# Memory keys and values computed among the tiles of x in the projections, and a routing stage in f32r

**Profile.** One profiled execution on the slowest core, in us unless ns is written; L12 is line 12 of the kernel. 1 busy time (PEld: TensorE's weight loads), 2 busy tenths in 40 slices (PEclk: granted clock), 3 DMA queues, 4 the chain that ended last, 5 costly groups with the idle time before them and its releaser, 6 DMA issues. The chain is left out here.

```text
span 2747.2 us, 40535 instructions
## 1 busy us (share of the span) xinstructions
PE 2514.8 (92%) x13520; PEld 2085.5 (76%) x13521; DVE 1785.7 (65%) x2491; ACT 1529.1 (56%) x2052; POOL 328.7 (12%) x325
## 2 busy tenths in 40 slices
PE   5999799959989895799999999999999999999993
PEld 4888655538876584578888898799789889978782
DVE  3231388653313426478788878888787887888884
ACT  4111488733123423266677766766776667677774
POOL 0000144300000002100101111111101101111110
PEclk9999899969999995699999999999999999999996
DMA  5111000016220132488899888988997898889894
GB/s 161 47 59 49 1 1 1 1 54 199 77 69 1 64 123 90 156 251 290 253 314 307 271 284 265 349 261 256 307 308 252 252 319 243 260 281 333 287 325 169
DMA packets 362309, 521.31 MB, mean 190 GB/s; under 512 B 13569, under 2 KB 306433, under 8 KB 362210
## 3 DMA queue, kind: packets, MB, share of 16 engines
q1 hardware_dynamic: 351058, 481.36, 52.9%
q0 software_dynamic: 11184, 39.07, 6.0%
HBM read 483.29 MB, written 37.10 MB: 189 GB/s over the span
## 5 line engine op out<-in xcount | busy, mean ns | idle before, releaser
L1535 ACT CAST first_w_hi<-w_raw 128x2048 fp32r<-128x2048 f32 x256 | 518.7, 2049 | 51.1 <-PE ps L1936 50.8
L1898 PE MATMUL ps<-e_x_parts,first_w_hi 128*128 128x320 f32 x1824 | 476.8, 348 | 0.0
L1898 PEld LDWEIGHTS ps<-e_x_parts,first_w_hi 128*128 128x128 f32 x1824 | 344.4, 189 | 0.2
L1541 DVE TENSOR_TENSOR e_more_lo<-w_raw,first_w_hi 128x2048 fp32r<-128x2048 f32 x130 | 297.1, 2286 | 0.0
L1541 DVE TENSOR_TENSOR e_more_lo<-e_more_raw,e_more_hi 128x2048 fp32r<-128x2048 f32 x129 | 294.5, 2283 | 1.4 <-ACT e_more_hi L1535 1.4
L1541 DVE TENSOR_TENSOR first_w_lo<-w_raw,first_w_hi 128x2048 fp32r<-128x2048 f32 x128 | 292.7, 2286 | 0.0
L1896 PE MATMUL ps<-e_x_parts,first_w_lo 128*128 128x160 f32 x1216 | 291.3, 240 | 1.2 <-DVE e_x_parts L1566 1.2
L1535 ACT CAST e_more_hi<-e_more_raw 128x2048 fp32r<-128x2048 f32 x130 | 255.1, 1972 | 61.5 <-PE ps L1936 53.4
L1896 PE MATMUL ps<-e_x_parts,e_more_lo 128*128 128x160 f32 x1216 | 288.2, 237 | 0.0
L1896 PEld LDWEIGHTS ps<-e_x_parts,first_w_lo 128*128 128x128 f32 x1216 | 234.3, 193 | 1.6 <-issue 1.6
L1896 PEld LDWEIGHTS ps<-e_x_parts,e_more_lo 128*128 128x128 f32 x1216 | 232.0, 191 | 0.0
(11 more groups left out here) (341 smaller groups left out, 5719.9 us busy)
## 6 DMA issues: line engine op xcount, KB each, us to landing
w_raw<-in_w_gate_up_dram SPq DMA_DIRECT2D x196, 1024.0 KB, 5.8
e_more_raw<-in_w_gate_up_dram SPq DMA_DIRECT2D x66, 1024.0 KB, 5.4
w_raw<-in_w_down_dram SPq DMA_DIRECT2D x64, 1024.0 KB, 6.0
e_more_raw<-in_w_down_dram SPq DMA_DIRECT2D x64, 1024.0 KB, 5.8
w_raw<-in_w_in_dram SPq DMA_DIRECT2D x12, 1024.0 KB, 5.3
w_raw<-in_w_xkv_dram SPq DMA_DIRECT2D x8, 1024.0 KB, 5.4
mix_y<-in_x_dram SPq DMA_DIRECT2D x8, 512.0 KB, 4.6
w_raw<-in_w_out_dram SPq DMA_DIRECT2D x4, 1024.0 KB, 5.1
```

Source lines behind the costliest of these rows:

```text
L1535: nc.scalar.copy(dst, src).then_inc(hi_done, 1)
L1541: nc.vector.tensor_tensor(dst, src, hi.bitcast(f32), ALU.subtract).then_inc(lo_done, 1)
L1898: last = nc.tensor.matmul(bank, w_hi[s][:, tile], xp[:, kk, :], start=False, stop=(kk == KT - 1), skip_group_check=True)
```

**Old kernel.**

- median of three runs: 2750.07 us (2750.06 to 2750.94)
- profiled execution, its own time: 2749.06 us
- span of its profile: 2747.2 us
- PE busy: 2514.8 us (92%)
- DVE busy: 1785.7 us (65%)
- ACT busy: 1529.1 us (56%)
- mean granted TensorE clock: 0.953 of full
- moved by DMA: 521.31 MB, 190 GB/s

**Task.**

```python
h = rms_norm(x, g_mix)
u, gate_b, gate_c, q, k, v = jnp.split(h @ w_in, splits, axis=-1)      # 12 units of 1024 x 256 weights
x = x + concat(conv part, stick-breaking attention) @ w_out
h = rms_norm(x, g_xattn)
m = rms_norm(mem, g_mem)                                              # 256 memory tokens
kv = (m @ w_xkv).reshape(bsz, n_mem, 2, XA_HEADS, XA_HEAD_DIM)        # 8 units; needs nothing of x
x = x + softmax_attention(h @ w_xq, kv[:, :, 0], kv[:, :, 1]) @ w_xo
h = rms_norm(x, g_ffn)
top_val, top_idx = lax.top_k(h @ w_router + b_router, 4)              # 32 experts, 4 per token
gates = jax.nn.softmax(top_val)
# tokens are sorted by expert; for every expert: clamped SwiGLU of h @ w_gate_up[e] + b_gate_up[e],
# @ w_down[e] + b_down[e], times the gate, added to x
out = rms_norm(x, g_final)
```

**Change tried.** There are two parts. First, the stage `stage_memory` is gone: the projections now treat the two tiles of `mem` as tiles 0 and 1 and the eight tiles of x as 2 to 9, and they begin with the eight units of `w_xkv`; one tile of x is normalised and turned in each of these units. Keys and values are kept in `k.q` for the time, stored to DRAM, and loaded in the residual stage. Second, the best four logits of a tile are picked in the residual stage; the routing stage has fewer and wider VectorE steps, writes the fields of the items earlier, uses f32r matmuls with the gate in two parts, gathers the first rows of the experts itself, and keeps the biases as two f32r parts in place of three bf16 parts; the low parts of the first weights are all made in the expert stage.

```diff
@@ stage_projections
+        groups = [(n, "mk" if n < KV // 2 else "mv", m, 0) for n in range(KV) for m in range(2)]
@@ sync
+                rows(0)
+                sp.dma_start(mem_gain, gain_row(g_mem)).then_inc(mem_g_in, 16)
+                rows(1)
+                k.ring.load(sp, 0)
+                k.ring.load(sp, 1)
+                sp.dma_start(gain, gain_row(g_mix)).then_inc(g_in, 16)
...
+                for t in range(4, TILES):
+                    k.ring.load(sp, t)
+                    rows(t)
...
+                sp.wait_ge(ev_act, GKV)
+                sp.dma_start(k.mk_dram, mk).then_inc(kv_stored, 16)
+                sp.dma_start(k.mv_dram, mv).then_inc(kv_stored, 16)
@@ scalar
-                for t in range(TT + 1):
-                    if t < TT:
-                        norm.act_stats(act, t)
-                    if t:
-                        norm.act_hi(act, t - 1)
-                    if t == TT // 2:
-                        k.ring.hi(act, 0, w_hi[:, 0, :])
+                norm.act_stats(act, 0)
+                norm.act_stats(act, 1)
+                norm.act_hi(act, 0)
+                norm.act_hi(act, 1)
+                k.ring.hi(act, 0, w_hi[:, 0, :])
+                norm.act_stats(act, 2)
                 k.ring.hi(act, 1, w_hi[:, 1, :])
+                for n in range(UNITS):
+                    if n < KV:
+                        if n + 3 < TILES:
+                            norm.act_stats(act, n + 3)
+                        if n + 2 < TILES - MT:
+                            norm.act_hi(act, n + 2)
@@ tensor
-                for t in range(TT // 2):
+                for t in range(MT):
                     norm.pe_turn(pe, t)
-                pe.wait_ge(norm.lo_done, TT)
+                pe.wait_ge(norm.lo_done, 2 * MT)
                 for g, (n, kind, f, th) in enumerate(groups):
+                    if 0 < n < KV and groups[g - 1][0] != n:
+                        norm.pe_turn(pe, n + 1)
@@ stage_residual
+                if router is None:
+                    sp.dma_start(k.mk[:, :, :], k.mk_dram).then_inc(kv_in, 16)
+                    sp.dma_start(k.mv[:, :, :], k.mv_dram).then_inc(kv_in, 16)
...
+                    if router is not None and t >= 3:
+                        pick(t - 3)
@@ stage_routing
-                step(V.memset(fields[:, :], 0.0))
-                for t in range(TT):
-                    step(V.max(best[:, t, :], k.logits[:, t, :]))
-                    step(V.max_index(besti[:, t, :], best[:, t, :], k.logits[:, t, :]))
...
-                for t in range(TT):
-                    step(V.tensor_tensor(base[:, t + 1, :], base[:, t, :], total[:, t, :], ALU.add))
+                step(V.tensor_tensor_scan(base[:, :, :].rearrange("p e t -> p (e t)"),
+                                          keep_sum[:, :, :].rearrange("p e t -> p (e t)"), total, 0.0, ALU.mult, ALU.add))
...
+                    for p, value in enumerate((tokid[:, q4], gate_hi[:, q4].bitcast(f32), gate_lo[:, q4])):
+                        last = V.tensor_tensor(worth[:, q4, p, :], in_item[:, q4, :], bc(value, narrow, 2), ALU.mult)
...
-                for u in range(SOME_LO):
-                    split_lo(u)
@@ gpsimd
+                for b, n_at in ((0, BLOCK), (1, REST)):
+                    pool.wait_ge(v, marks[f"rows{b}"])
+                    nc.gpsimd.indirect_dma_start(
+                        out=k.xg[0:n_at, b, :], out_offset=None, in_=k.h_rows,
+                        in_offset=bass.IndirectOffsetOnAxis(ap=k.rows[0:n_at, 0, b:b + 1], axis=0)
+                    ).then_inc(k.x_first, 16)
@@ tensor
-                    for b, at in ((0, slice(0, BLOCK)), (1, slice(BLOCK, CAP))):
-                        last = nc.tensor.matmul(ps[0:at.stop - at.start, 2 + b, 0:2 * ITEMS], in_off[:, q, at],
+                    for b, at in ((0, slice(0, BLOCK)), (1, slice(REST, CAP))):
+                        last = nc.tensor.matmul(ps[:, 2 + b, 0:3 * ITEMS], in_off[:, q, at],
@@ stage_experts, vector
-                dve.sem_inc(lo_done, SOME_LO)
-                for u in range(SOME_LO, RAW + 1):
-                    split_lo(dve, 0, u)
+                split_lo(dve, 0, 0)
                 for q in range(4):
                     x_lo_part(dve, 0, q)
+                for u in range(1, RAW + 1):
+                    split_lo(dve, 0, u)
```

More of the change, by code:

```diff
@@ L239, in x_ready, with parts @@
             eng.wait_ge(x_in[t % 2], 16 * (t // 2 + 1))
[L241 to L244, removed]
+            if t == MT:
+                eng.wait_ge(g_in, 16)
+        def parts(t):
+            at = SEQ - MEM + t * P if t < MT else (t - MT) * P
+            return slice(at, at + P)
+        norm = RowNorm(nc, ctx, "p", lambda t: xt[t % 2], x_ready, lambda t: mem_gain if t < MT else gain,
+                       lambda e: e.wait_ge(mem_g_in, 16), k.ident, k.eps, [ps[:, b, :] for b in range(2)],
+                       lambda t, q: (k.act_hi[:, 4 * q:4 * q + 4, parts(t)], k.act_lo[:, 4 * q:4 * q + 4, parts(t)]),
+                       scratch=scratch, tiles=TILES)
         kinds = ["u", "u", "c", "c", "b", "b", "q", "q", "k", "k", "v", "v"]
-        groups = []
-        for n, kind in enumerate(kinds):
+        groups = [(n, "mk" if n < KV // 2 else "mv", m, 0) for n in range(KV) for m in range(2)]
+        GKV = len(groups)
+        for n, kind in enumerate(kinds, KV):
             if kind == "v":
@@ L264, in stage_projections @@
             index[(kind, f, th)] = g
-        unit_end = [max(g for g, x_ in enumerate(groups) if x_[0] == n) + 1 for n in range(12)]
+        unit_end = [max(g for g, x_ in enumerate(groups) if x_[0] == n) + 1 for n in range(UNITS)]
         sem_of = {"act": ev_act, "dve": ev_dve}
@@ L275, in _, with rows @@
             def _(sp):
-                sp.dma_start(gain, gain_row(g_mix)).then_inc(g_in, 16)
-                for t in range(TT):
+                def rows(t):
                     if t >= 2:
@@ L280, in _ @@
                         sp.wait_ge(norm.sumsq_done, t - 1)
[L281 to L289, removed]
-                    k.ring.load(sp, n)
+                    source = mem[0, t * P:(t + 1) * P, :] if t < MT else x[0, (t - MT) * P:(t - MT + 1) * P, :]
+                    sp.dma_start(xt[t % 2], source).then_inc(x_in[t % 2], 16)
+                rows(0)
[4 more added lines that the diff above has]
+                sp.dma_start(gain, gain_row(g_mix)).then_inc(g_in, 16)
+                rows(2)
+                rows(3)
+                k.ring.load(sp, 2)
+                k.ring.load(sp, 3)
+                for j in range(3):
+                    with nc.allow_non_contiguous_dma(reason="512 taps a row, once"):
+                        sp.dma_start(wc[:, j, :], w_conv[0, j, :].rearrange("(f p) -> p f", p=P)).then_inc(wc_in, 16)
+                for t in range(4, TILES):
+                    k.ring.load(sp, t)
+                    rows(t)
+                for n in range(TILES, KV + 5):
+                    k.ring.load(sp, n)
+                sp.wait_ge(ev_act, GKV)
+                sp.dma_start(k.mk_dram, mk).then_inc(kv_stored, 16)
+                sp.dma_start(k.mv_dram, mv).then_inc(kv_stored, 16)
+                for n in range(KV + 5, UNITS + RAW):
+                    k.ring.load(sp, n)
+                sp.wait_ge(kv_stored, 32)
                 sp.wait_ge(wc_in, 48)
@@ L325, in _ @@
             def _(dve):
[L326 to L332, removed]
+                norm.dve_rows(dve, 0)
+                norm.dve_rows(dve, 1)
+                norm.dve_lo(dve, 0)
+                norm.dve_lo(dve, 1)
+                k.ring.lo(dve, 0, w_hi[:, 0, :], w_lo[:, 0, :])
+                norm.dve_rows(dve, 2)
                 k.ring.lo(dve, 1, w_hi[:, 1, :], w_lo[:, 1, :])
-                dve.wait_ge(wc_in, 48)
                 g = steps = 0
-                for n in range(12):
+                for n in range(UNITS):
+                    if n < KV:
+                        if n + 3 < TILES:
+                            norm.dve_rows(dve, n + 3)
+                        if n + 2 < TILES - MT:
+                            norm.dve_lo(dve, n + 2)
+                    elif n == KV:
+                        norm.dve_lo(dve, TILES - 2)
+                        norm.dve_lo(dve, TILES - 1)
+                        dve.wait_ge(wc_in, 48)
                     while g < len(groups) and groups[g][0] == n:
@@ L390, in _ @@
                     for kk in range(KT):
-                        if kind == "v":
+                        if kind == "mk":
+                            out, m, tok = ps[:, 2 + g % BK, 0:MEM], slice(f * P, (f + 1) * P), slice(SEQ - MEM, SEQ)
+                            last = mm3(nc, out, wh[:, kk, m], wl[:, kk, m], k.act_hi[:, kk, tok],
+                                       k.act_lo[:, kk, tok], kk == 0, kk == KT - 1)
+                        elif kind == "mv":
+                            out, tok = ps[:, 2 + g % BK, 0:256], parts(f)
```

(110 more changed lines are left out.)

293 lines of the change are left out of this document (145 added, 148 removed).

**Predicted.** Up to the routing TensorE was taken to set the end, inside it VectorE and then fp32 matmuls. From 2750 us, minus 30 for the front and minus 31 for the routing gave 2689 us, range 2672 to 2710.

**Effect.** New time over old: 0.9709, so faster.

| | before | after |
|---|---|---|
| median | 2750.09 us | 2670.29 us (2669.98 to 2670.86, 4 runs) |
| ratio | | 0.9709, 95% interval 0.9693 to 0.9726 |
| span of the profile | 2747.2 us | 2668.2 us |
| mean granted clock | 0.953 | 0.966 |

The change gains 79.8 us; 61 were forecast, and the time lies 1.7 us under the range.

A forecast was written before the change was run, and what follows sets the result against it.

The forecast's parts named there:

- The front: Memory stage and projections: the memory stage goes, its work returns in the projections at plus 38 us; net minus 30.
- the 68 us of the dropped stage: Memory stage: it goes whole, 67.8 us from its first issue to the next stage's.
- The first memory matmul: Start of the projections: estimated at 22 us, after two tiles and one weight split.
- the first unit: Projections, first 1024 x 256 memory weights: 8 us at the low clock.
- the other seven: Projections, remaining memory units: about 7.2 us each, for 48 matmuls and one turn (a tile's transposition on TensorE).
- The split chain: Memory units in the projections: a chain of splits about as long as a unit's 48 matmuls and one turn.
- the third group of x: Projections, third set of 24 matmuls making one result for x: starts near 93 us instead of 55, plus 38.
- The routing up to the first x parts: Routing stage: the last x part, at 1145.7 us before, should come near 1110, minus 36.
- the old wait of 18.7 us: Routing: VectorE waited on fp32 matmuls until 1125; as single-pass f32r they should keep up, done near 1091.
- The first expert item: After the routing: four weight splits of 2.3 us follow the x parts on VectorE and delay this item, plus 5.
- The expert loop: Experts: keeps its work; 2 MB of stores and 2 MB of loads fit in idle DMA.
- The slower case: Memory units: TensorE starved, low clock, 16 us each, routing still matmul-bound: about 2762 us; chance of slower 0.03.

**Why the prediction was wrong: both parts gain, but three terms were mis-sized and fp32 was only half of a cause.**

**The main cause.** The gain of 79.8 us has two independent halves. With the memory keys and values moved and nothing else, the kernel took 2712.2 us (minus 37.8); with the routing and expert part and nothing else, 2708.1 us (minus 41.9); the sum is 79.7. In the first half the memory matmuls fill the time in which TensorE had waited for tiles of x: with the tiles of x made after the memory units instead of among them, 27.7 us were lost again, and TensorE stood idle for 17 us that are busy in the new kernel. In the second half the largest piece is the end of a slow stretch of 64 fp32 matmuls that make the lists of rows and gates: every second of them had a stationary tile of 32 columns, and widening that tile to 128 columns in the kernel before, and nothing else, took 20.2 us off. Another 5.2 us of this half are an idle stretch of TensorE that is gone from the expert loop, and its cause is open.

**The front, forecast minus 30, measured minus 38.0 between the starts of the residual stage.** The mechanism (the memory stage goes, its matmuls fill idle time in the projections) and the 68 us of the dropped stage were right. The step that failed is the size of what the projections gain in time, forecast as 38 us and measured as 30.0. The first memory matmul was put at 22 us and came at 20.2; the first unit was put at 8 us and took 7.4; the other seven at 7.2 each and took 6.62, seven times 0.6. The split chain of ScalarE and VectorE was taken to be as long as the matmuls, and it is shorter: TensorE was busy for all of the 39.8 us between 34.6 and 74.4, VectorE for 27.8 of them and ScalarE for 26.8. So the third group of x began at 85.9 and not at 93. Another 1.4 us come from the start of that group, which ran at the low clock for 3 us in the old kernel and runs at full clock in the new one. Against that, the old group had been read as starting at 55 us, and it started at 54.0. These three add up to 7.5 of the 8 us.

**The routing up to the first x parts, forecast minus 36, measured minus 36.7.** The size was right and one reason was not. From the stage's start to the last x part it took 92.4 us before and 55.7 after; the largest piece, from VectorE's last product to the lists, went from 27.9 to 5.0. The forecast gave that piece to the change of the list matmuls from fp32 to f32r. The step that failed is the cause it named for the old wait of 18.7 us. With the type put back to fp32, and with it the whole gate in place of its two parts, the stage took 0.2 us longer up to the lists: the wait for the matmuls grew by 3.6 us, and the VectorE steps without the split of the gate were 3.4 shorter. The kernel took 5.9 us more, 7.0 by the profiles, of which 1.9 had come before the routing and 5.1 lie at another place (see the expert loop below). What had made the old matmuls slow is fp32 together with a stationary tile of 32 columns beside one of 128: the same 128 instructions took 39.5 us that way and 17.2 with both tiles at 128. The edit of the tile in the old kernel confirms it: the matmuls took 17.7 us, and the wait of 18.7 was gone. f32r cures it as well: with the 32-column tile back in the new kernel, in f32r, it took 2671.5 us, 1.2 more. As the change made both edits, the forecast got its size with one of two sufficient cures; that it was not hurt by the wrong cause is luck. Each of the two edits hides what the other is worth, so neither "type" nor "width" has a price of its own in the new kernel. The other pieces are read from the traces and were not taken apart by runs: 10.1 us from the VectorE steps up to the last product; 4.3 from there to the lists beyond what the wide tile gave (9.3 us with it alone, 5.0 now), as the fields of the items and two weight splits no longer stand between; and 3.6 from the lists to the x parts, with the gather started early and against it the bias and first weight split ahead of the x parts.

**The first expert item, forecast plus 5, measured nothing.** The forecast had four weight splits of 2.3 us on VectorE behind the x parts hold up the first item. From the last x part to the x parts of the next item it took 41.4 us before and 41.2 after, by these rows of VectorE, before and after:

```profile
1187.08 0.88 DVE L1566 TENSOR_TENSOR e_x_parts<-ps,e_x_parts 128x320 fp32r<-128x320 f32 x2
```

```profile
1113.42 0.88 DVE L1554 TENSOR_TENSOR e_x_parts<-ps,e_x_parts 128x320 fp32r<-128x320 f32 x2
```

The step that failed is the overlap: the splits fit under the first two units, and TensorE waited for none of them between 1072.5 and 1129 us. It comes out of the routing at the low clock, and its first unit, 32 matmuls from 1072.5 us on of which the first 26 are 0.24 us apart, takes 7.0 us, about as long as three splits (6.9).

**The expert loop, forecast as unchanged, measured minus 5.2.** This step failed for one place of it. The old kernel stood still for 3.35 us on TensorE ahead of its first item of one block, with nothing in the profile that it waited for, and then ran over 3 us at half clock; the new one goes through. The gap stayed when only the memory part was made, it was gone when only the routing part was made, it stayed in the kernel before with the wide tile, and it came back (3.25 us) when the new kernel's lists were put back to fp32, an edit that leaves the experts' code as it is. So it is not the experts' own change that removes it. In the old kernel the stretch of the gap, 1203 to 1208 us, holds one packet on each of two queues of the kind "instruction" (queue, kind: packets, MB, share):

```profile
q8 instruction: 1, 0.02, 1.7%
q14 instruction: 1, 0.01, 1.3%
```

Such packets alone tell nothing, as the new kernel has one on each queue at the same place and no gap. But over 7 us from about 1 us before the last matmul of the item ahead, q8 carries two packets in each of the four kernels with the gap (the old one, the old one with the memory part alone or with the wide tile alone, the new one with fp32 lists) and one in each of the four without. That fits code that has to be loaded when the branch is first taken, depending on where it lies. The two go together in eight traces, which is not a cause shown: no run changed only the place of the code, and the cause stays open. The Trainium skill, "Runtime: NRT & Kernel Launch", section "Terms", says that the instruction memory of an engine is refilled in blocks of 16 KiB; the packets of q8, two in 0.03 MB, agree with that size, and those of q14, 0.01 MB each, are smaller.

**The sum of the misses.** Of the 8 us of the front 1.2 are given back by the start of the routing, in the stages between; with the 0.7 of the routing, 5.2 of the first item and 5.2 of the gap that makes 17.9 of the 18.8 us between 61 forecast and 79.8 measured. Most of the rest is the difference between the profile's spans (79.0) and the medians. All the larger misses have one sign, so a range that reached 17 us below the forecast was too narrow.

**The slower case.** The forecast put it at 2762 us, with TensorE at the low clock in the memory units and 16 us for each. It did not happen: only the first 17 memory matmuls were 0.21 us apart, the others 0.12, and a unit took 6.62 us with its turn. Its sum does not come out either: eight units at 16 us are 70 more than forecast, which gives 2759, and that leaves 3 us for list matmuls whose wait was 18.7.

**What to carry to other kernels.**

Matmul work that needs nothing of the current stage is best put where TensorE waits for its operands, and worth the idle time that it fills and the low clock that came with it: here 27.7 of 37.8 us came from the mixing, and not from dropping a stage with its barrier. Where several edits hit one wait at once, each must be undone alone and made alone before any is given its price; undone alone, both cures of the list matmuls (the type and the wide tile) looked nearly worthless, and made alone the wide tile was worth 20 us. Small tiles are not cheap matmuls: look at the time from one matmul to the next and at the granted clock of the stretch before narrowing a stationary tile.

**What the runs showed of the hardware that was not expected.**

- An unbroken run of fp32 matmuls that alternated between 128 and 32 stationary columns left TensorE at 1.2 GHz for all of its 39 us, with the engine busy by the profile the whole time. With both at 128 columns, still in fp32, the matmuls of the same kernel began at 1087.7 us, the granted clock was 0.59 from 1089 to 1094 and 1.00 from 1094 on. The waits of the old kernel also show 0.27 us of idle on the weight load at each of 63 places there (17.2 us in all), and none with equal widths:

```profile
PEld ps L1407 <- issue: 17.2, 63, 0.3
```

  How much of the 22 us is the clock and how much these idles was not taken apart. The Trainium skill, "TensorE: Matmul & The Clock Gate", section "What's actually happening", says that activity releases the throttle; in this stretch the profile shows a busy engine for 39 us without that, and the measurement decides. As the ends of matmuls in a profile are modelled, how busy the array was during those idles is not shown.
- Full width alone does not bring the full clock. The f32r list matmuls of the kernel after, all 128 columns wide, ran at 0.50 for all of their 15.3 us, busy for 14.8; one quarter of them (us, busy time and instructions of PE, PEld, DVE, ACT, POOL, clock, DMA share, GB/s):

```profile
1044.60:1048.40 3.80, 3.72 (x16) 3.49 (x16) 3.76 (x5) 0.00 (x0) 0.00 (x0) 0.50 0.02 4
```

- In f32r the same change between 128 and 32 columns has no such idle, and the narrow pairs are a little faster at the low clock: 16 instructions in 3.18 us, against 3.72 with full widths.
- fp32 at full clock took 0.103 us an instruction (32 in 3.3 us, in the kernel after with fp32 lists), two instructions a matmul, so 0.206 us for 116 columns: 4.3 cycles a column at 2.4 GHz. The Trainium skill, "FP8 and Floating Point Precision", section "TensorE Precision Notes", has true fp32 as four passes through the array, and the trace agrees.
- Loading a bias tile of 128 columns took 97 ns in bf16 and 188 ns in f32r. The 154 bias matmuls of the loop cost nothing more for it: behind the gap the shift between the two kernels changes by 0.5 us over the whole loop. The Trainium skill, "TensorE: Matmul & The Clock Gate", section "Weight-path perf modes — Fast Weight Load (FWL) and DoubleRow", keeps the fast load for types other than fp32; by that rule, the trace agrees for bf16, and for f32r if it counts as fp32, as the profile prints it.
